# Attention: the products of the row maxima between the two halves of a slot's scores

## What was changed

In the loop over the slots on TensorE, `unit(g + AHEAD)` moves from behind the second half of the scores to the place between the halves, ahead of the second half. In the slots with `turn_out` the unit stays behind `mix`, where it was. The other engines' programs are unchanged.

```diff
                     if g in turn_slot:
                         turn_out(turn_slot[g], min(g + AHEAD, TOTAL))
+                    if g + AHEAD < TOTAL and g not in turn_slot:
+                        unit(g + AHEAD)
                     if 0 <= g + LATE < TOTAL:
                         score(g + LATE, 1)
-                    if g + AHEAD < TOTAL and g not in turn_slot:
-                        unit(g + AHEAD)
                     if 0 <= g < TOTAL:
                         mix(g)
                     if g + AHEAD < TOTAL and g in turn_slot:
                         unit(g + AHEAD)
```

## The program it belongs to

```python
s = (jnp.einsum('bqhd,bkhd->bhqk', qn, k_nope)
     + jnp.einsum('bqhd,bkd->bhqk', qr, k_rope)).astype(jnp.float32) * scale
p = jax.nn.softmax(s, axis=-1).astype(v.dtype)
return jnp.einsum('bhqk,bkhd->bqhd', p, v)
```

## The kernel as it stood

| | before |
|---|---|
| median of 3 runs | 3468.3 us (3468.02 to 3468.94) |
| the profiled execution's own time | 3466.53 us |
| its span in the trace | 3464.7 us |
| TensorE busy, of the span | 3328.6 us (96%) |
| VectorE busy | 2282.7 us (66%) |
| ScalarE busy | 1629.9 us (47%) |
| GpSimd busy | 959.1 us (28%) |
| VectorE busy from 1000 to 1100 us, within the attention | 87.66 us |
| ScalarE busy there | 79.20 us |
| GpSimd busy there | 84.52 us |
| L1372, a unit's first weight load: TensorE's loads idle until a reduction (L1573) ended | 21.9 us, 44 times |
| L1372, a unit's product: TensorE idle until a reduction ended | 3.7 us, 8 times |

### One profiled run, no edit

The page is one execution under the profiler, slowest core; times in us unless marked ns, Lnnn a source line. Parts: engine busy times, 40 slices in busy tenths (PEclk is TensorE's granted clock), DMA queues, the critical chain, the costliest instruction groups (busy, mean ns, idle before and its releaser), DMA issues. The chain is left out here.

```text
span 3464.7 us, 52285 instructions
## 1 busy us (share of the span) xinstructions
PE 3328.6 (96%) x19164; PEld 2873.6 (83%) x19165; DVE 2282.7 (66%) x3964; ACT 1629.9 (47%) x2114; POOL 959.1 (28%) x539
## 2 busy tenths in 40 slices
PE   8999989997999999999899599999999999999997
PEld 7888878885777777777788489999999999999996
DVE  5444457766888888887688855555555555555578
ACT  2111134444777777787444323333333333333477
POOL 2000000004888888888122110011111111111112
PEclk9999999998999999999899799999999999999998
DMA  4223347767233332220344245555555555555676
GB/s 178 101 106 115 142 169 243 264 242 210 40 66 72 65 69 53 42 45 15 126 155 160 104 150 164 175 176 176 172 162 169 176 170 162 171 176 176 211 258 224
DMA packets 350294, 506.17 MB, mean 146 GB/s; under 512 B 108384, under 2 KB 244448, under 8 KB 344912
## 3 DMA queue, kind: packets, MB, share of 16 engines
q1 hardware_dynamic: 336784, 457.39, 40.8%
q0 software_dynamic: 13088, 47.06, 5.8%
q10 hardware_dynamic: 288, 0.00, 0.0%
HBM read 366.03 MB, written 138.36 MB: 146 GB/s over the span
## 5 line engine op out<-in xcount | busy, mean ns | idle before, releaser
L64 PE MATMUL psum<-xeT_hi,w_hi 128*128 128x320 f32 x2048 | 634.3, 310 | 0.0
L66 PE MATMUL psum<-xeT_hi,w_lo 128*128 128x320 f32 x2048 | 632.8, 309 | 0.0
L65 PE MATMUL psum<-xeT_lo,w_hi 128*128 128x320 f32 x2048 | 632.8, 309 | 0.0
L2753 DVE TENSOR_TENSOR w_lo<-shared,w_hi 128x2048 fp32r<-128x2048 f32 x190 | 427.5, 2284 | 32.3 <-ACT w_hi L2588 32.2
L2588 ACT ACTIVATE w_hi<-shared 128x2048 fp32r<-128x2048 f32 x192 | 358.2, 1907 | 187.2 <-PE psum L66 187.2
L64 PEld LDWEIGHTS psum<-xeT_hi,w_hi 128*128 128x128 f32 x2048 | 384.4, 188 | 0.9
L65 PEld LDWEIGHTS psum<-xeT_lo,w_hi 128*128 128x128 f32 x2048 | 384.4, 188 | 0.6
L66 PEld LDWEIGHTS psum<-xeT_hi,w_lo 128*128 128x128 f32 x2048 | 384.4, 188 | 0.0
L2375 POOL DMA_INDIRECT xe<-x,idx_next x48 | 77.3, 1610 | 919.8 <-DVE gate_next L2790 853.3
L1573 DVE TENSOR_REDUCE mx<-psum 128x1 f32<-128x1024 f32 x256 | 311.2, 1219 | 23.2 <-PE psum L1372 19.9
L2822 DVE TENSOR_TENSOR h<-gated,psum 128x320 f32<-128x320 f32 x128 | 62.1, 485 | 331.8 <-PE psum L66 297.6
(11 more groups left out here) (466 smaller groups left out, 7850.0 us busy)
## 6 DMA issues: line engine op xcount, KB each, us to landing
shared<-in_w_gate SPq DMA_DIRECT2D x64, 1024.0 KB, 5.1
shared<-in_w_up SPq DMA_DIRECT2D x64, 1024.0 KB, 8.8
shared<-in_w_down SPq DMA_DIRECT2D x64, 1024.0 KB, 5.1
xT<-xaT SPq DMA_DIRECT2D x20, 1024.0 KB, 6.4
rec<-rec SPq DMA_DIRECT2D x20, 768.0 KB, 3.6
shared<-rec SPq DMA_DIRECT2D x20, 768.0 KB, 5.7
shared<-in_x SPq DMA_DIRECT2D x20, 512.0 KB, 5.4
cq_hi<-xT SPq DMA_DIRECT2D x20, 512.0 KB, 6.3
```

Source lines behind the costliest of these rows:

```text
L64: pe.matmul(out, a[0], b[0], start=first, stop=False)
L65: pe.matmul(out, a[0], b[1], start=False, stop=False)
L66: return pe.matmul(out, a[1], b[0], start=False, stop=last)
L2753: v.tensor_tensor(w_lo[n % 4][:], raw[n % 4], w_hi[n % 4][:].bitcast(F32), ALU.subtract).then_inc(s["lo_made"], 1)
```

## Measured

Change in run time: +2.0%.

The changed kernel takes 3535.64 us (3532.64 to 3537.88, 4 runs) against 3468.16 us: ratio 1.0197, 95% interval 1.0185 to 1.021. That is 67.5 us slower; the forecast was 3526 us, 3498 to 3545.

What follows compares the result with a forecast made beforehand. TensorE was taken to bound the attention stage, with no later slack. A loss of 0.21 us in some 258 slots, 54 us, plus an estimated 4 us behind turned outputs made 58 us: 3526 us, range 3498 to 3545.

Steps and rivals of the forecast that it cites:

- What bounds the stage: Attention stage: TensorE sets the time, busy 99.40 of 100 us; the cost stays on its path, no later slack.
- The ring: Attention, two slots: last score product, exponentials, subtraction, reduction, unit's load, score products; claimed 5.98 us against 5.56 before.
- The ring's part of the sum: Attention slots with scores and a unit: 0.21 us lost in each of some 258, 54 us.
- the low end of its range: Case where turned outputs reset the two-slot loop so that only half the slots pay: about 3498 us.
- The slot behind a turned output: Attention, behind each turned output: the reduction comes later still; an estimated 4 us for all of these.
- The rival of a mere reordering cost: Second half of the scores: splitting the score products itself costs, not a wait; 3530 us or more, no chance given.
- The way to a faster kernel that the prediction named: VectorE takes the reduction before the delayed subtraction, less waiting behind turned outputs: 3457 us; chance of faster 0.03.

## Afterwards

### Why the prediction was right, and which step was mis-sized

**The cause.** The kernel became 67.5 us slower because TensorE, which was 99.4% busy in the attention, now comes to the two products of a unit of row maxima before VectorE has reduced the unit ahead of it. The weight loads of these units waited for a reduction 134 times for 84.9 us in the changed kernel, 44 times for 21.9 us before. TensorE's busy share, read from 1000 to 1100 us, fell from 99.4 to 95.8%. By the starts of TensorE's products from slot 10 to slot 255 of the 272, which take 67.3 us more than before, 50 us lie at units that wait for a reduction. The move does two things at once. The unit comes three score products (0.69 us) earlier, and the second half of the scores, with all that hangs on it, comes two products (0.46 us) later. Both eat the same 0.67 us that lay between the end of a reduction and the next unit.

**What bounds the stage** was said rightly: TensorE's own order, with nothing to give the loss back later. The attention grew by 71 us, from 846.1 to 916.7, and the kernel by 67.5.

**The ring** (last score product, two exponentials, subtraction, reduction, the second next unit, the score products behind it) was forecast at 5.98 us for two slots, and measured at 5.98, against 5.56 before; no two slots in a row of the changed kernel took less than 5.96. That it runs through VectorE is shown: with half of the subtraction (0.69 us instead of 1.22) the ordinary slots ran at 2.78 to 2.80 us each, waits of the units' loads for reductions fell from 126 to 38, and 30 us came back. In the old order the same cut gave 3 to 5 us, since no ring was closed there. By the Trainium skill, PSUM — Partial Sum Buffer, section Engine vs sequencer instructions, the queues of ScalarE, VectorE and GpSimd are strictly first in, first out, while a weight load of TensorE may overlap products under way. The traces agree on both: the reduction, whose input lay ready, began only as the late subtraction ended (1033.18 behind 1032.04 + 1.22), and an unhindered unit's load began with the last score product ahead of it.

**The ring's part of the sum was mis-sized.** It was put at 0.21 us in each of 258 slots, 54 us, and measured 25. There are 260 slots with scores and a unit, and 36 of them turn an output, so that their unit did not move: 224 slots changed. Of the 174 of them that were read and do not follow a turned output, only 88 had a unit that waited. The likely reason, not tested alone, is that a slot loses time to the ring only where no other wait has already made room. The prediction had this as the low end of its range: with only half the slots paying, it put the whole at 3498 us. For the ring that is what happened, and the time came out higher because of the places that follow.

**The slot behind a turned output was mis-sized the other way**, at 4 us for all, and measured 26. There the unit of the turned slot stands late, and the next unit must wait for its reduction alone. With three instead of six score products between the two, the wait of the load grew from 0.35 to 1.05 us, and the loss in product starts from 0.20 to 0.91, in 36 such slots. That the ring does not make it is shown: with the subtraction halved, which opened the ring, TensorE's idle time there stayed at 0.61 us (0.63 with the full subtraction) and the 36 slots still lost 23 us. With the unit moved only in the slots behind turned outputs and in those that open a block, the kernel took 3498.39 us, 31 us more than before; by the product starts of its traced execution, 22 us lay behind turned outputs, and 12 in the opening slots, whose units waited as well.

**The first products of a block with the values** were not in the forecast, and cost 7 us. They wait until ScalarE has copied the finished block out of PSUM, and the unit's two products had covered this wait. In the changed kernel the other waits hide much of it (TensorE idle for 5.5 us, 3.0 before); with the ring opened by the halved subtraction it came out at 17.7 us. So opening one ring does not give its whole part back, and the parts above hold for the full change only.

**The slots that turn an output** were not in it either, since their own order is unchanged, and cost another 7 us. VectorE takes the turned output out of the two banks only behind its late subtraction, so the unit that needs the banks starts later (4 us), and the transposes wait longer for a reduction (2 us).

The 58 us of the forecast were therefore a ring that was put too large by 29 us, and other places that were put too small by 36, of which 14 had no term at all. That the sum came out near was luck; its parts did not.

**The rival of a mere reordering cost** (splitting the score products is itself slow) was tried by dose: with the unit behind one, two and all three products of the second half the kernel took 3516.37, 3500.34 and 3466.95 us, against 3535.64 ahead of all three. The shortest two slots in a row fell with it, from 5.96 us ahead of all three to 5.73 behind one and the 5.54 of TensorE's own work behind two. A split inside one half costs less than the clean split between the halves, and a unit that does not wait takes its usual 0.47 us wherever it stands, so the split is not what costs.

The way to a faster kernel that the prediction named, VectorE reducing ahead of the delayed subtraction, needs another order on VectorE, and was not tried; whether it would close another ring stays open. Of the 67.3 us that were summed, 2 are not put down to a place.

### What to carry to other kernels

- When a product group moves in a full TensorE stream, follow not only its own wait but everything that it passes: the groups behind it come later, and each may feed the queue whose result the moved group needs. Here a shift of 0.69 us and one of 0.46 us met in one slack of 0.67 us.
- Take the length of the loop over as many slots as its buffers are apart, and compare it with that many slots of the bounding engine; then look separately at the irregular slots, where buffers are handed over or outputs turned. More than a third of this loss (26 of 67 us) lay in 36 of 224 changed slots, and 7 us in slots whose order did not change.
- A group of products between a producer and its reader is also cover for somebody else's wait; ask who loses it. The Trainium skill, Perfetto Trace Analysis, section Optimization Strategies, advises to speed up the engines that TensorE waits for; here halving VectorE's subtraction gave 30 us in the new order and 3 to 5 in the old, so it was the place of the unit and not VectorE's load that had made it one to wait for.

### What the runs showed of the hardware

A weight load that a wait had held back cost more than its wait: at 1034.44 in the changed kernel the unit's load was released, and the product of the next line started 0.57 us later (1035.01), where two products that follow on take 0.46. The same holds in all 36 slots behind a turned output, before and after the change: the unit's two products take 0.57 us there. So each such release costs about 0.11 us beside the idle time that the trace shows, and a wait that the trace does not put down as idle time of TensorE at all still delays it. The granted clock did not fall for TensorE's idle times, 0.6 us behind most turned outputs and 1.1 us at the longest: it was 1.00 in each 100 us from 900 to 1500 us.
